# Fused attention layer on one core: the last query block's second-chunk scores, maxima and exponentials taken per map, and the exponentials moved ahead of the evictions

## The chip, the cores and the metric

One core of a Trainium2 chip. The metric is the device time of one execution in microseconds (us); lower is better. Engines: TensorE (PE; PEld is its weight load), VectorE (DVE), ScalarE (ACT), GpSimd (POOL) and SyncE (SP, which only issues transfers). Each engine works through its own queue in order and waits on counters (semaphores) that other instructions raise.

## The reference, cut to what matters

A layer of width 1024 on 1024 tokens, float32. Branch A is differential attention: 8 heads, each with two score maps over the same keys, and the output uses the difference of the two softmaxes. Branch B is windowed attention; gates, an output projection, layer norms and an MLP follow.

```
s = einsum('bqhmd,bkhmd->bhmqk', qb, k) * scale + bias   # m = 0, 1: the two maps
s = where(mask, s, NEG_INF)                              # a query block of 128 rows sees keys up to its own end
p = softmax(s)
attn = p[:, :, 0] - lam * p[:, :, 1]
o = einsum('bhqk,bkhe->bqhe', attn, v)
```

## The kernel before

**Stages.** The kernel normalises x, projects it, runs branch A (about 69 us to 515 us of the span), branch B (to about 700 us), then gates, output projection and MLP. Every float32 product is made of parts: a matrix is cut into a high part (ACT) and a low part (DVE or POOL), and three matmuls add up (`three`, L586 to L590). The projections of the next head run inside the attention of the present one, so that TensorE always has matmuls.

**Branch A.** For head h the loop runs over 8 query blocks i of 128 rows; `step = 8h + i`. Block i has (i+1)*128 keys, in one chunk of at most 512 keys (i < 4) or two (i >= 4). For each chunk c and map m one *unit* of scores is formed in one of three PSUM banks, used in turn; the order of units is chunk by chunk, and the two maps in each chunk. A bank is reused when `scores_read` has counted the unit three before it. Between them stands a written-out list of projection half-groups: `HALVES[i]` of them in block i, each 12 matmuls of 512 columns; block 7 has one.

What each engine does in block 7, in its order:

- **TensorE** (L681 to L715): `block_a(0)`, the two units of chunk 0 (L694, two matmuls each); the half-group (L588 to L590); `block_a(1)`, the two units of chunk 1; the transposes of block 6's probabilities (L614, seven 128x128 tiles in two batches, b0 and b1); block 5's product with the values, `attend_a` (L677, L678). Then block 0 of the next head: its scores, a half-group, and the transposes of block 7's probabilities, which wait for `probs_ready` from VectorE (L708).
- **VectorE** (L1533 to L1585): for chunk 0 two reductions (L1551, a custom operation that adds the bias, writes the scores to SBUF and gives the row maximum; a small read of the accumulator follows each); then `combine(step - 1)`, block 6's difference of maps (L1525, L1526, and L1529 once per chunk); then chunk 1's two reductions; then the maximum over chunks (L1561) and its negative (L1562), for both maps at once, which raises `max_ready`. Next `batch_lo` (L1387), the low parts of block 6's transposed probabilities, b0 and b1, which needs ACT's high parts; `sum_halves` (L1516) for block 5. Then the next head's block 0: a memset, two reductions, L1562, and only then `combine` of block 7, whose L1529 raises `probs_ready`.
- **ScalarE** (L1021 to L1048): in block 7 first `group_hi`, the eviction of the finished projection (L921 for the value projection; L917 in the last head, where the group belongs to branch B); then `batch_hi` (L898), the high parts of block 6's transposed probabilities, b0 and b1; then `exp_a` (L1015), which waits for `max_ready` and takes both maps' exponentials with their row sums; then `out_rows` of block 5 (L1004, L1007 and the store of an earlier row, L996). Blocks 0 to 3 take `exp_a` first instead.
- **GpSimd**: the low parts of the weights (L1239), the bias of the next head (L1247), and at the change to branch B two small copies and a memset (L1276, L1283).

After the last head, branch B's first step needs the low part of a query projection (`qk_lo`, L1409, after ACT's L917) before its scores (`scores_b`, L625) can start.

Of the kernel before, what the change touches and what calls it, by code (L numbers as in the profile page):

```python
# [9 lines left out]
ALU = mybir.AluOpType  # L10
# [6 lines left out]
NT = SEQ // P  # L17
# [3 lines left out]
A_HEADS = 8  # L21
# [77 lines left out]
SCORE = {s: n for n, s in enumerate(SCORES)}  # L99
# [29 lines left out]
def program(nc, x, ln_in_g, ln_in_b, rel_bias, w_in, lambda_q1, lambda_k1, lambda_q2, lambda_k2, subln_g, sinks,  # L129
# [6 lines left out]
    with ExitStack() as ctx:  # L136
# [80 lines left out]
        mx = small[:, 42:50].rearrange("p (s m c) -> p s m c", s=2, m=2)  # L217
        neg_max = small[:, 50:54].rearrange("p (s m) -> p s m", s=2)
# [366 lines left out]
        def _(pe):  # L585
# [95 lines left out]
            for h in range(A_HEADS):  # L681
                at = 0
                for i in range(NT):
                    if i == 0:
                        pe.wait_ge(freed_dve, freed(False, LAST[TILE[("ka", h)]]))
                        pe.wait_ge(q_doubled, h + 1)
                    def block_a(c):
                        keys = slice(c * HALF, min((c + 1) * HALF, (i + 1) * P))
                        for m in range(2):
                            unit = SCORE[("a", h, i, m, c)]  # L690
                            if unit >= 3:
                                pe.wait_ge(scores_read, unit - 2)
                            for part in range(2):
                                mm = pe.matmul(SC[unit % 3][:, 0:keys.stop - keys.start], q_a[h % 2][m][part][:, i * P:(i + 1) * P],  # L694
                                               k_a[h % 2][m][:, keys], start=part == 0, stop=part == 1)
                            mm.then_inc(scores_done, 1)

                    block_a(0)
                    step = h * NT + i
                    for piece in range(HALVES[i]):  # L700
                        group(*ORDER[6 * (h + 1) + at // 2], range(at % 2 * 4, at % 2 * 4 + 4))
                        at += 1
                        if piece == 0:
                            if i >= 4:
                                block_a(1)
                            if step >= 1:
                                for b in range(1 + (step - 1) % NT // 4):
                                    pe.wait_ge(probs_ready, probs_count(step - 1) + b + 1)  # L708
                                    transposes(("pa", (step - 1) // NT, (step - 1) % NT, b))
                            if step >= 2:  # L710
                                attend_a((step - 2) // NT, (step - 2) % NT)
                            if i == 1:
                                pe.wait_ge(freed_act, freed(True, LAST[TILE[("va", h)]]))
                                for b in range(2):
                                    transposes(("va", h, b))  # L715
# [166 lines left out]
        def _(act):  # L882
# [127 lines left out]
                    store_rows(n - 1)  # L1010

            def exp_a(h, i):
                act.wait_ge(max_ready, h * NT + i + 1)
                for m in range(2):
                    e = act.activation(s_a[:, i % 2, m, 0:(i + 1) * P], s_a[:, i % 2, m, 0:(i + 1) * P], ACT.Exp,  # L1015
                                       bias=neg_max[:, i % 2, m:m + 1], accum_out=sums[:, i % 2, m:m + 1])
                e.then_inc(exp_done, 1)
# [3 lines left out]
            for h in range(A_HEADS):  # L1021
                at = 0
                for i in range(NT):
                    step = h * NT + i
                    if i < 4:
                        exp_a(h, i)
                    for piece in range(HALVES[i]):
                        done = ORDER[6 * (h + 1) + at // 2] if at % 2 else None
                        if done and i != 1:
                            group_hi(*done)  # L1030
                        at += 1
                        if piece == 0:
                            if step >= 1:
                                for b in range(1 + (step - 1) % NT // 4):
                                    batch_hi(("pa", (step - 1) // NT, (step - 1) % NT, b))
                            if i >= 4:
                                exp_a(h, i)
                            if i == 1:
                                for b in range(2):
                                    batch_hi(("va", h, b))  # L1040
                                group_hi(*done)
                    if step >= 2:
                        out_rows(step - 2, (step - 2) // NT, (step - 2) % NT)
                    if i == 5 and h < A_HEADS - 1:
                        double_queries(h + 1)
                    splits_at = (1, 4, 5) if h == A_HEADS - 1 else (1, 4, 6)
                    if i in splits_at:
                        split_weights(3 * (h + 1) + splits_at.index(i) + 1)  # L1048
# [19 lines left out]

            for s in range(B_STEPS):
                slot, first = s % 2, 0 if s % NT else CHUNK  # L1070
                act.wait_ge(max_ready, A_HEADS * NT + s + 1)
                act.wait_ge(sink_set, s + 1)
                for c in range(4):
                    e = act.activation(s_b[:, slot, c, first:193], s_b[:, slot, c, first:193], ACT.Exp,
                                       bias=neg_max4[:, slot, c:c + 1], accum_out=sums4[:, slot, c:c + 1])
                e.then_inc(exp_done, 1)
                if s == 0:
                    for b in range(2):
                        batch_hi(("pa", A_HEADS - 1, NT - 1, b))
                    out_rows(A_HEADS * NT - 2, A_HEADS - 1, NT - 2)  # L1080
                if s == 1 or s % 2 == 0 and 2 <= s < B_STEPS - 4:
                    group_hi(*ORDER[B_GROUP + s // 2])
                if s == 1:
                    out_rows(A_HEADS * NT - 1, A_HEADS - 1, NT - 1)
                    store_rows(A_HEADS * NT - 1)
                    act.wait_ge(v_zero, 2)
                    for b in range(2):
                        batch_hi(("vb", 0, b))
                if s >= B_STEPS - 2:
                    act.wait_ge(yb_lo, 1)  # L1090
                    gate_raw(TILE[("gb", 0)], s - (B_STEPS - 2))
                if s >= 1:
                    probs_hi(s - 1)
                if s >= 2:
                    o_rows_b(s - 2)
                if s % NT in (1, 3):
                    split_weights(TILE[("qb", 0)] + s // NT * 2 + s % NT // 2 + 2)
                if s == B_STEPS - 4:
                    yb_high(0, B_STEPS - 5)
# [275 lines left out]
        def _(dve):  # L1375
            ticks = [0]

            def link(ins):
                ticks[0] += 1
                ins.then_inc(dve_chain, 1)  # L1380
                dve.wait_ge(dve_chain, ticks[0])
# [151 lines left out]
            for h in range(A_HEADS):  # L1533
# [4 lines left out]
                for i in range(NT):  # L1538
# [6 lines left out]
                    for c in range(chunks):  # L1545
                        for m in range(2):
                            lo, hi = c * HALF, min((c + 1) * HALF, (i + 1) * P)
                            n = SCORE[("a", h, i, m, c)]
                            dve.wait_ge(scores_done, n + 1)
                            off = (NT - 1 - i) * P  # L1550
                            dve.tensor_tensor_reduce(out=s_a[:, slot, m, lo:hi], in0=SC[n % 3][:, 0:hi - lo],  # L1551
                                                     in1=bias_a[:, h % 2, off + lo:off + hi], scale=1.0, scalar=MASKED,
                                                     op0=ALU.add, op1=ALU.max, accum_out=mx[:, slot, m, c:c + 1]).then_inc(scores_read, 1)
                        if c == 0 and i > 4:
                            combine(step - 1)
                        if c == 0 and late is not None:
                            qk_lo(*late)
                            late = None
                    dve.wait_ge(scores_read, SCORE[("a", h, i, 1, chunks - 1)] + 1)
                    if chunks == 2:  # L1560
                        link(dve.tensor_tensor(mx[:, slot, :, 0], mx[:, slot, :, 0], mx[:, slot, :, 1], ALU.max))  # L1561
                    dve.tensor_scalar(neg_max[:, slot, :], mx[:, slot, :, 0], -1.0, None, ALU.mult).then_inc(max_ready, 1)  # L1562
                    if i == 0 and h:
                        combine(step - 1)
                    for piece in range(HALVES[i]):
# [302 lines left out]
```

## Time and profile before

| | |
|---|---|
| median of 3 runs | 1809.54 us (1808.69 to 1810.73) |
| profiled execution | 1807.46 us, of which the span from first to last instruction is 1805.7 us |
| busy share of the span | PE 98%, PEld 82%, DVE 60%, ACT 41%, POOL 37% |
| mean granted TensorE clock | 0.997 |
| chain of work that ended last | PE 88%, DVE 4%, ACT 3%, POOL 2%, issue 2% |

The page gives the busy time of each engine, the chain that ended last and the costliest groups of instructions. TensorE is busy nearly throughout, so what counts is the time that it stands still, and which instruction ends each standstill. A matmul of 512 columns is recorded with about 390 ns, but matmuls overlap: the next one starts about 0.23 us after it. Starts, not durations, give TensorE's pace.

### The profile page before, as it was taken

What the parts mean: (1) busy time and instruction counts of PE and PEld (TensorE: products, weight loads), DVE (VectorE), ACT (ScalarE), POOL (GpSimd) and SP (SyncE); (2) the same over time, 40 slices, a digit from 0 to 9 for tenths busy, and PEclk for the clock granted to TensorE, in tenths of its full rate; (3) what the DMA queues carried; (4) which work ended last, traced back from release to release, by engine and by line L of the source; (5) the groups of instructions that cost most, each with busy time, mean ns of one, the idle gap of its engine ahead of it and who ended that gap; (6) DMA issues with size and microseconds to landing.
All of it is one profiled execution on the core that took longest, in us unless ns stands there. A gap on an engine that the chain in (4) does not pass through costs nothing.

```text
span 1805.7 us, 25434 instructions
## 1 busy us (share of the span) xinstructions
PE 1766.9 (98%) x8815; PEld 1476.3 (82%) x8815; DVE 1085.4 (60%) x2356; ACT 743.5 (41%) x1592; POOL 661.9 (37%) x662
## 2 busy tenths in 40 slices
PE   6999999999999999999999999999999999999998
PEld 4788888888878888888888888788888888888886
DVE  6477777777665553102423574777666667777667
ACT  5466666666556665210221132322233333222232
POOL 4311111121134443222222240555556656555570
PEclk9999999999999999999999999999999999999999
DMA  7311111111121101134232430211211111211212
GB/s 256 127 36 38 44 37 48 37 46 36 34 52 35 33 24 36 47 94 148 97 105 93 152 117 1 82 47 48 68 46 46 46 46 46 69 47 46 65 39 94
DMA packets 143399, 117.91 MB, mean 65 GB/s; under 512 B 23556, under 2 KB 130252, under 8 KB 143308
## 3 DMA queue, kind: packets, MB, share of 16 engines
q1 hardware_dynamic: 134092, 112.52, 20.3%
q10 hardware_dynamic: 9216, 4.20, 0.8%
q8 instruction: 54, 0.88, 0.2%
q14 instruction: 37, 0.30, 0.1%
HBM read 99.88 MB, written 21.53 MB: 67 GB/s over the span
## 4 chain that ended last, share of the span: by engine, by line
PE 88%; DVE 4%; ACT 3%; POOL 2%; issue 2%; DMA 0%; DVEq 0%; ACTq 0%; POOLq 0%
PE bank L588 26%; PE bank L590 26%; PE bank L589 26%; PE bank L614 4%; PE bank L694 3%; PE bank L677 2%; POOL w_lo L1239 1%; PE bank L625 1%; DVE mix L1551 1%; ACT mix L1015 1%; PE bank L678 1%; POOL hT_lo L1262 1%; ACT w_hi L892 1%; DVE mix L1529 0%; DVE small L1416 0%
## 5 line engine op out<-in xcount | busy, mean ns | idle before, releaser
L588 PE MATMUL bank<-hT_hi,w_hi 128*128 128x512 f32 x1296 | 515.1, 397 | 9.5 <-POOL w_lo L1239 4.9
L590 PE MATMUL bank<-hT_hi,w_lo 128*128 128x512 f32 x1296 | 506.8, 391 | 0.0
L589 PE MATMUL bank<-hT_lo,w_hi 128*128 128x512 f32 x1296 | 505.9, 390 | 0.0
L1239 POOL TENSOR_TENSOR w_lo<-w_raw,w_hi 128x256 fp32r<-128x256 f32 x260 | 185.5, 745 | 611.7 <-ACT w_hi L892 611.6
L588 PEld LDWEIGHTS bank<-hT_hi,w_hi 128*128 128x128 f32 x1296 | 244.1, 188 | 64.7 <-POOL hT_lo L1262 7.9
L590 PEld LDWEIGHTS bank<-hT_hi,w_lo 128*128 128x128 f32 x1296 | 243.9, 188 | 52.4
L589 PEld LDWEIGHTS bank<-hT_lo,w_hi 128*128 128x128 f32 x1296 | 244.3, 189 | 47.5
L588 PE MATMUL bank<-y_hi 128*128 128x512 f32 (+1 forms) x548 | 205.9, 376 | 0.8 <-issue 0.8
L589 PE MATMUL bank<-y_lo,y_hi 128*128 128x512 f32 (+1 forms) x548 | 203.2, 371 | 0.0
L590 PE MATMUL bank<-y_hi,y_lo 128*128 128x512 f32 (+1 forms) x548 | 203.2, 371 | 0.0
L1329 POOL TENSOR_TENSOR y_lo<-y_full,y_hi 128x512 fp32r<-128x512 f32 x98 | 131.8, 1373 | 165.9 <-ACT y_hi L1174 165.9
L1737 DVE SCALAR_TENSOR_TENSOR y_full<-bank,y_full 128x512 f32<-128x512 f32 x64 | 44.3, 692 | 187.0 <-ACT y_full L1171 187.0
L1772 DVE TENSOR_TENSOR res<-res,bank 128x512 f32<-128x512 f32 x208 | 132.5, 677 | 0.0
L1333 POOL TENSOR_TENSOR y_lo<-y_full,y_hi 128x512 fp32r<-128x512 f32 x98 | 125.5, 1306 | 16.7 <-DVE y_full L1740 16.7
L1551 DVE CUSTOM_DVE_ANT_0 mix<-bank,aux 128x512 f32<-128x512 f32 (+2 forms) x192 | 99.1, 552 | 48.6 <-PE bank L694 48.1
L1325 POOL TENSOR_TENSOR w_lo<-w_raw,w_hi 128x1024 fp32r<-128x1024 f32 x31 | 79.8, 2575 | 122.1 <-ACT w_hi L1166 122.1
L588 PEld LDWEIGHTS bank<-y_hi 128*128 128x128 f32 x548 | 103.0, 188 | 18.9 <-issue 1.2
L589 PEld LDWEIGHTS bank<-y_lo,y_hi 128*128 128x128 f32 x548 | 103.1, 188 | 17.8
L590 PEld LDWEIGHTS bank<-y_hi,y_lo 128*128 128x128 f32 x548 | 103.0, 188 | 17.8
L1174 ACT ACTIVATE y_hi<-y_full 128x512 fp32r<-128x512 f32 x98 | 54.2, 620 | 147.4 <-DVE y_full L1740 147.4
L1015 ACT ACTIVATE mix<-mix,small 128x256 f32<-128x256 f32 (+7 forms) x128 | 98.2, 769 | 37.7 <-DVE small L1562 36.9
L1740 DVE TENSOR_TENSOR y_full<-y_full 128x512 f32<-128x512 f32 x112 | 111.2, 1013 | 2.1
(202 smaller groups left out, 2992.3 us busy)
## 6 DMA issues: line engine op xcount, KB each, us to landing
w_raw<-in_w_in_dram SPq DMA_DIRECT2D x100, 256.0 KB, 3.3
w_raw<-in_w_ff_dram SPq DMA_DIRECT2D x64, 256.0 KB, 4.1
y_full<-in_w_ff_dram SPq DMA_DIRECT2D x32, 512.0 KB, 3.8
bias_rows<-bias_line SPq DMA_DIRECT2D x3, 1536.0 KB
res<-in_x_dram SPq DMA_DIRECT2D x8, 512.0 KB, 6.5
x_spill<-res SPq DMA_DIRECT2D x8, 512.0 KB, 6.0
o_spill<-o_buf ACTq DMA_DIRECT2D x64, 64.0 KB, 1.6
w_raw<-in_w_branch_b_dram SPq DMA_DIRECT2D x16, 256.0 KB, 3.9
```

Source lines behind the costliest of these rows:

```text
L588: pe.matmul(bank, lhs[0], rhs[0], start=start, stop=False)
L589: pe.matmul(bank, lhs[0], rhs[1], start=False, stop=False)
L590: return pe.matmul(bank, lhs[1], rhs[0], start=False, stop=stop)
L614: mm = pe.transpose(TR[n % 2][:, at * P:(at + 1) * P], src, ident[:, :])
L1015: e = act.activation(s_a[:, i % 2, m, 0:(i + 1) * P], s_a[:, i % 2, m, 0:(i + 1) * P], ACT.Exp, bias=neg_max[:, i % 2, m:m + 1], accum_out ...
L1239: ins = pool.tensor_tensor(w_tile(n, 1)[:, at:at + 2], w_raw[:, at:at + 2, :], w_tile(n, 0)[:, at:at + 2].bitcast(F32), ALU.subtract)
L1325: pool.tensor_tensor(w[1][:, n % 2], w_raw[:, :, :], w[0][:, n % 2].bitcast(F32), ALU.subtract).then_inc(w_lo_done, 1)
L1329: pool.tensor_tensor(w2[1][:, slot, :], w2_full[:, slot, :], w2[0][:, slot, :].bitcast(F32), ALU.subtract).then_inc(w2_lo, 1)
L1333: pool.tensor_tensor(u[1][:, slot, :], u_full[:, slot, :], u[0][:, slot, :].bitcast(F32), ALU.subtract).then_inc(u_lo, 1)
L1551: dve.tensor_tensor_reduce(out=s_a[:, slot, m, lo:hi], in0=SC[n % 3][:, 0:hi - lo], in1=bias_a[:, h % 2, off + lo:off + hi], scale=1.0, sc ...
L1740: dve.tensor_tensor(blocks[:, dst, :], blocks[:, a, :], blocks[:, b, :], op).then_inc(signal, 1)
L1772: ins = dve.tensor_tensor(total, total, bank, ALU.add)
```

## The change

In block 7 of each head: TensorE takes the unit of map 0 of chunk 1 ahead of the half-group, that of map 1 behind it as before. VectorE makes the maximum and its negative per map, right behind each map's chunk-1 reduction, so L1561 and L1562 are issued twice with one column each in place of once with two; `max_ready` now counts two per block, and ScalarE waits for it map by map in block 7. ScalarE takes `exp_a` of block 7 ahead of `group_hi` and both `batch_hi`. Nothing else moves: `combine(step - 1)` stays between the two chunks.

```diff
-                    def block_a(c):
+                    def block_a(c, maps=range(2)):
...
-                        for m in range(2):
+                        for m in maps:
...
                     block_a(0)
+                    if i == NT - 1:
+                        block_a(1, [0])
...
                             if i >= 4:
-                                block_a(1)
+                                block_a(1, range(i == NT - 1, 2))
...
             def exp_a(h, i):
-                act.wait_ge(max_ready, h * NT + i + 1)
                 for m in range(2):
+                    act.wait_ge(max_ready, 2 * (h * NT + i) + (m + 1 if i == NT - 1 else 2))
...
-                    if i < 4:
+                    if i < 4 or i == NT - 1:
                         exp_a(h, i)
...
-                            if i >= 4:
+                            if 4 <= i < NT - 1:
                                 exp_a(h, i)
...
-                act.wait_ge(max_ready, A_HEADS * NT + s + 1)
+                act.wait_ge(max_ready, 2 * A_HEADS * NT + s + 1)
...
+                            if c and i == NT - 1:
+                                dve.wait_ge(scores_read, n + 1)
+                                link(dve.tensor_tensor(mx[:, slot, m, 0:1], mx[:, slot, m, 0:1], mx[:, slot, m, 1:2], ALU.max))
+                                dve.tensor_scalar(neg_max[:, slot, m:m + 1], mx[:, slot, m, 0:1], -1.0, None, ALU.mult).then_inc(max_ready, 1)
                         if c == 0 and i > 4:
                             combine(step - 1)
...
-                    dve.wait_ge(scores_read, SCORE[("a", h, i, 1, chunks - 1)] + 1)
-                    if chunks == 2:
-                        link(dve.tensor_tensor(mx[:, slot, :, 0], mx[:, slot, :, 0], mx[:, slot, :, 1], ALU.max))
-                    dve.tensor_scalar(neg_max[:, slot, :], mx[:, slot, :, 0], -1.0, None, ALU.mult).then_inc(max_ready, 1)
+                    if i < NT - 1:
+                        dve.wait_ge(scores_read, SCORE[("a", h, i, 1, chunks - 1)] + 1)
+                        if chunks == 2:
+                            link(dve.tensor_tensor(mx[:, slot, :, 0], mx[:, slot, :, 0], mx[:, slot, :, 1], ALU.max))
+                        dve.tensor_scalar(neg_max[:, slot, :], mx[:, slot, :, 0], -1.0, None, ALU.mult).then_inc(max_ready, 2)
```

## Rows read from the trace of the kernel before

**Rows 1.** The page, busy time, share of the span and instructions of each engine.
```profile
PE 1766.9 (98%) x8815; PEld 1476.3 (82%) x8815; DVE 1085.4 (60%) x2356; ACT 743.5 (41%) x1592; POOL 661.9 (37%) x662
```

**Rows 2.** Waits, 69 to 540 us: engine, tile, line, releaser: us, times, longest.
```profile
PEld bank L614 <- DVE mix L1529: 5.8, 14, 0.8
PE bank L588 <- POOL w_lo L1239: 4.9, 8, 0.6
```

**Rows 3.** Timeline of PE, block 7 of a head and block 0 after: start, us.
```profile
340.87 0.39 PE L694 MATMUL bank<-y_hi 128*128 128x512 f32 x1
...
344.50 0.39 PE L694 MATMUL bank<-y_hi 128*128 128x512 f32 x1
...
350.54 0.39 PE L590 MATMUL bank<-hT_hi,w_lo 128*128 128x512 f32 x1
351.00 1.21 PE L614 MATMUL bank<-ident,mix 128*128 128x128 f32 x7
```

**Rows 4.** Timeline of DVE, the same stretch.
```profile
342.86 0.16 DVE L1525 RECIPROCAL small<-small 128x2 f32<-128x2 f32 x1
...
345.53 0.68 DVE L1551 CUSTOM_DVE_ANT_0 mix<-bank,aux 128x512 f32<-128x512 f32 x1
...
346.14 0.68 DVE L1551 CUSTOM_DVE_ANT_0 mix<-bank,aux 128x512 f32<-128x512 f32 x1
...
347.06 0.17 DVE L1562 TENSOR_SCALAR small<-small 128x2 f32<-128x2 f32 x1
347.13 1.15 DVE L1387 TENSOR_TENSOR y_lo<-bank,y_lo 128x512 fp32r<-128x512 f32 x2
...
349.26 0.58 DVE L1562 TENSOR_SCALAR small<-small 128x2 f32<-128x2 f32 x1
...
350.19 1.42 DVE L1529 SCALAR_TENSOR_TENSOR mix<-mix,small 128x512 f32<-128x512 f32 x2
```

**Rows 5.** Timeline of ACT, the same stretch.
```profile
344.69 0.60 ACT L921 ACTIVATE aux<-bank 128x512 f32<-128x512 f32 x1 [3.06 <-PE bank L590]
346.04 0.98 ACT L898 ACTIVATE y_lo<-bank 128x512 fp32r<-128x512 f32 x2 [0.75 <-PE bank L614]
347.26 1.15 ACT L1015 ACTIVATE mix<-mix,small 128x1024 f32<-128x1024 f32 x1 [0.24 <-DVE small L1562]
...
348.41 1.14 ACT L1015 ACTIVATE mix<-mix,small 128x1024 f32<-128x1024 f32 x1
...
349.54 0.39 ACT L1004 ACTIVATE o_buf<-o_buf,small 128x128 f32<-128x128 f32 x1
```

**Rows 6.** First of seven boundaries between heads: timeline of DVE, chain of waits.
```profile
120.73 0.68 DVE L1551 CUSTOM_DVE_ANT_0 mix<-bank,aux 128x512 f32<-128x512 f32 x1
```
```profile
126.46 0.66 PE bank L614 x4
```

**Rows 7.** Last of the seven boundaries between heads: the same two views.
```profile
457.70 0.68 DVE L1551 CUSTOM_DVE_ANT_0 mix<-bank,aux 128x512 f32<-128x512 f32 x1
```
```profile
463.11 0.66 PE bank L614 x4
```

**Rows 8.** Timelines of DVE, POOL and PE where branch B begins.
```profile
513.42 0.69 DVE L1551 CUSTOM_DVE_ANT_0 mix<-bank,aux 128x512 f32<-128x512 f32 x1 [0.56 <-PE bank L694]
...
514.97 1.82 DVE L1562 TENSOR_SCALAR small<-small 128x2 f32<-128x2 f32 x1
515.04 1.75 DVE L1409 SCALAR_TENSOR_TENSOR y_lo<-bank,y_hi 128x512 fp32r<-128x512 f32 x1
```
```profile
514.92 0.95 POOL L1283 MEMSET y_hi<- 128x1024 f32 x1
515.81 0.95 POOL L1283 MEMSET y_lo<- 128x1024 f32 x1
```
```profile
516.87 0.33 PE L625 MATMUL bank<-y_hi 64*128 64x128 f32 x2 [0.93 <-DVE y_lo L1409]
```

**Rows 9.** PE's longest standstill near branch A; stretches: us, busy PE, PEld, DVE, ACT, POOL, clock, DMA.
```profile
69.47 0.44 PE L694 MATMUL bank<-y_hi 128*128 128x128 f32 x1 [2.92 <-ACT y_hi L930]
```
```profile
69.00:73.00 4.00, 3.52 (x11) 3.03 (x12) 1.50 (x8) 1.21 (x5) 0.00 (x0) 0.57 0.61 219
...
515.00:519.00 4.00, 3.07 (x27) 2.63 (x26) 3.73 (x16) 2.47 (x4) 1.76 (x2) 1.00 0.06 16
```

## The prediction

> **What bounds the kernel now.** I began with the busy times of the page: TensorE is busy for 98% of the span [rows 1], so a change helps only if it removes time in which TensorE stands still, and hurts if it makes it stand. Next I read who ends TensorE's standstills in branch A. The list of waits shows little: TensorE waits for low parts of weights once per head, 0.6 us at most, and its weight load waits 14 times for the combined probabilities of L1529 [rows 2]. That is two batches at each of the seven boundaries between heads. Only this second kind touches block 7, so I read one such boundary engine by engine in the timelines.
>
> The reader is to see three things there. First, TensorE is almost saturated: its last projection matmul starts at 350.54, the next could start about 0.23 us later, at 350.77, and the transposes of block 7's probabilities start at 351.00 [rows 3]. The stall to be won is 0.23 us per boundary. Second, VectorE reduces chunk 1 of block 7 at 345.53 although it ended chunk 0 at 342.86: the 2.67 us between them are `combine` of block 6 [rows 4]. Third, ScalarE does its evictions at 344.69 and 346.04, in time that it would otherwise spend waiting for the maxima, and starts the exponentials at 347.26 [rows 5].
>
> **The change, part by part.** I count from the start of map 0's chunk-1 reduction, 345.53 in this boundary.
>
> *TensorE's order.* The unit of map 0 moves ahead of 12 matmuls; the number of matmuls and the end of block 7 stay. Its bank was read in block 6, so nothing waits. Its scores are there some 2.7 us earlier (344.50 against about 341.8, [rows 3]), but VectorE is in `combine` until 345.53 and takes them no earlier than now. Worth nothing by itself.
>
> *Maxima per map.* Today the second reduction starts at 346.14 and the negative maximum is out at 347.06 + 0.17 = 347.23, 1.09 us later [rows 4]. With one column the small operations have no row of their own; between nothing (wholly hidden) and one full extra pair (1.09 − 0.61 = 0.48 us of VectorE time, where 0.61 is the distance of two reductions) I take the full 0.48. So map 0's maximum is ready at +1.09, and map 1's, one reduction and pair later, at about +2.1. Nobody else waits for these 0.48 us: what follows on VectorE will wait for ScalarE, below.
>
> *Exponentials first on ScalarE.* Exponential 0 starts at +1.12, exponential 1 follows 1.15 later at +2.27 (its maximum is ready before), and the next instruction 1.13 later at +3.40 [rows 5]. Today the exponentials end at 349.54, +4.01, so they gain 0.6 us. Behind them now stand the evictions: the value copy starts at +3.40 instead of 344.69 (−0.84), and the high parts of block 6's probabilities start after about 0.55 us of it, at +3.95, instead of 346.04 (+0.51). Both are 3 to 4 us later. No transfer is among the moved instructions; the row store (L996) stays behind them with `out_rows`, and SyncE's loads and GpSimd's weight parts are paced by other work. The late value copy itself harms nobody: its bank is wanted two blocks later.
>
> *What is late next.* VectorE's `batch_lo` needs those high parts. The first takes 0.60 [the 512-column copy of rows 5], so `batch_lo` starts at +4.58 instead of 347.13 (+1.60); the second is ready by about +4.93 (0.98 us for both) and doesn't delay it. Behind `batch_lo` in VectorE's queue stand `sum_halves`, the next head's block 0 and then `combine` of block 7, so this wait is passed on whole. From `batch_lo` to the first L1529 it is 350.19 − 347.13 = 3.06 us today; 0.41 of it is one L1562 that took 0.58 in place of 0.17 [rows 4] beside a GpSimd copy that would then be over, which leaves 2.65. So L1529 starts at +7.23, and the transposes 0.81 later (351.00 − 350.19, [rows 3, 4]) at +8.04. Today they start at +5.47. **This boundary loses 2.6 us**, and TensorE stands still from 350.77 (+5.24) for 2.8 us.
>
> In the first boundary the transposes start at 126.46 − 120.73 = +5.73 [rows 6], in the last at 463.11 − 457.70 = +5.41 [rows 7]; measured against +8.04 they lose 2.3 and 2.6 us. Seven boundaries at 2.5 us make **17.5 us**. The steps could be off by 0.4 us each way, 15 to 20.
>
> *The change to branch B.* Here TensorE already waits 0.93 us for L1409, which is held until 516.79, as is L1562, while GpSimd's memsets run [rows 8]. L1409 now waits for an eviction behind the exponentials. If map 1's maximum escapes the memsets, L1409 starts as they end and takes about 0.69 us (a 512-column reduction of that length stands in rows 8): +0.65 us. If it is held to 516.79, exponential 1 (1.13), the eviction (0.6) and L1409 (0.69) follow in a row, and TensorE starts at about 519.3: +2.5 us. No row decides; I take the middle, **1.6 us**.
>
> *TensorE's clock.* In the longest standstill near branch A, 2.92 us, TensorE afterwards ran at a granted clock of 0.57 on average over 4.00 us, that is mostly at the lower level of 1.2 GHz; after the 0.93 us standstill the clock stayed at 1.00, 2.4 GHz [rows 9]. The new standstills of 2.8 us lie next to the first. One such fall costs (1 − 0.57) × 3.52 us of busy time = 1.5 us; as the first transposes after the stall go at VectorE's pace anyway, I take 1.3. Between no fall and eight, 0 to 12 us, I take six falls, nearest to that one row but not wholly trusting it: **8 us**. The Trainium skill, "TensorE: Matmul & The Clock Gate", section "HAM oscillation — how this bites in real kernels", says that a loop which lets TensorE wait in every pass can be throttled anew in every pass; that would make it eight falls, the upper end just named. The trace agrees with it in that one fall after 2.92 us.
>
> **The sum.** 17.5 + 1.6 + 8 = 27 us. The profiled execution took 1807.46 us (span 1805.7), so about 1834.5; the median of the runs shown lies 2.1 us above that execution, so some 1836, of which I give **1835 us**. About 0.2%, 3.6 us, is what a measurement of this kernel can tell from no change.
>
> **The rivals.**
>
> *The clock holds.* The stalls come as worked out but TensorE stays at 2.4 GHz: 1809.5 + 17.5 + 1.6 = 1828.6. For it: only one standstill of this length is in the trace, and it lies where transfers were heavy and no projection ran. Against it: that one did lose the clock. Chance 0.22.
>
> *The exponentials gain what they were moved for.* If VectorE reduced map 0's chunk 1 at 342.86, ahead of `combine`, everything above would come 2.67 us earlier: transposes at +5.37 against the +5.24 at which TensorE is ready, and the stalls of today (0.23 seven times, and at best the 0.93 at branch B) would shrink. The most to be had is 2.5 us, 1807. The point that decides is where `combine` of block 6 stands, and in the diff it stays between the chunks; the rival needs VectorE's order to differ from what I read, or the evictions' delay to be taken up by slack that I overlooked between `batch_lo` and L1529. Against it: those instructions stand in one queue, with 0.23 us to spare on TensorE. Chance 0.05, nearly all of it within 0.2%.
>
> *More than one stall per boundary.* If ScalarE's and VectorE's pile-up also reaches block 1 of the next head, another 1 to 2 us is lost seven times: 1845 to 1850. Against it: both work in the shadow of TensorE's stall and are free again when it ends (ScalarE at about +7.7, transposes at +8.04). Chance 0.08.
>
> My forecast keeps 0.65. Its own range is 1826 to 1844; down to the first rival's lower bound (15 us of stalls, no fall: 1826) and up towards the third, the range is 1825 to 1845. Slower by over 0.2%: 0.95; within 0.2%: 0.035; faster by over 0.2%: 0.015.
>
> **What would show it.** In the changed profile: exponentials of block 7 starting about 1.1 us after map 0's chunk-1 reduction; ScalarE's L921 behind them instead of 3 us before; VectorE's first L1387 waiting for L898; TensorE's list of waits showing L614 held by L1529 seven times for 2.5 to 3 us; L625 waiting longer than 0.93 us; a granted clock below 1.00 after most of these. I am wrong if L921 and L898 still come before the exponentials' end without delay, if chunk 1 is reduced before `combine`, or if TensorE's new standstills are under 1 us; the clock term is wrong if it stays at 1.00 after stalls of 2.5 us and more.

## The result and the profile after

The changed kernel takes **1836.6 us** (median of 4 runs, 1835.34 to 1837.49) against 1809.77 us for the kernel before on the same chip: a ratio of 1.0148, 95% interval 1.0130 to 1.0165, so 26.8 us or 1.5% slower. The prediction was 1835 us, range 1825 to 1845. The profiled execution took 1835.34 us, its span is 1833.6 us, 27.9 us longer than that of before.

Page of the changed kernel: busy time of each engine, and the chain that ended last by engine.

```profile
PE 1774.4 (97%) x8815; PEld 1483.6 (81%) x8815; DVE 1082.7 (59%) x2372; ACT 743.5 (41%) x1592; POOL 661.0 (36%) x662
...
PE 78%; DVE 8%; ACT 6%; issue 4%; POOL 3%; DMA 0%; DVEq 0%; SPq 0%; ACTq 0%; POOLq 0%
```

TensorE has the same 8815 matmuls as in [rows 1] and 7.5 us more busy time: the work is the same, some of it ran at the lower clock. The other 20 us are standstill. The waits of TensorE over the whole span say where (engine, tile, line, releaser: us, times, longest):

```profile
PE bank L614 <- DVE mix L1531: 18.9, 8, 2.7
...
PE bank L625 <- DVE y_lo L1411: 1.6, 1, 1.6
...
PE bank L588 <- POOL y_lo L1311: 1.2, 1, 1.2
```

L1531 is the line that was L1529. Before, it held the weight loads ([rows 2]), 0.8 us at the longest, and the transposes themselves for only 0.3 us at the longest, as this line of the same list of before says:

```profile
PE bank L614 <- DVE mix L1529: 0.8, 3, 0.3
```

Now it holds the transposes for up to 2.7 us. Here is the first boundary between two heads, engine by engine (start us, us, instruction, idle time before it and its releaser). First VectorE:

```profile
120.24 0.68 DVE L1553 CUSTOM_DVE_ANT_0 mix<-bank,aux 128x512 f32<-128x512 f32 x1
...
121.15 0.15 DVE L1559 TENSOR_SCALAR small<-small 128x1 f32<-128x1 f32 x1
121.22 0.68 DVE L1553 CUSTOM_DVE_ANT_0 mix<-bank,aux 128x512 f32<-128x512 f32 x1
...
122.14 0.15 DVE L1559 TENSOR_SCALAR small<-small 128x1 f32<-128x1 f32 x1
124.71 1.15 DVE L1389 TENSOR_TENSOR y_lo<-bank,y_lo 128x512 fp32r<-128x512 f32 x2 [2.42 <-ACT y_lo L900]
...
127.47 1.41 DVE L1531 SCALAR_TENSOR_TENSOR mix<-mix,small 128x512 f32<-128x512 f32 x2
```

ScalarE in the same stretch:

```profile
121.34 1.15 ACT L1017 ACTIVATE mix<-mix,small 128x1024 f32<-128x1024 f32 x1 [5.00 <-DVE small L1559]
...
122.49 1.14 ACT L1017 ACTIVATE mix<-mix,small 128x1024 f32<-128x1024 f32 x1
...
123.62 0.58 ACT L923 ACTIVATE aux<-bank 128x512 f32<-128x512 f32 x1
124.10 0.96 ACT L900 ACTIVATE y_lo<-bank 128x512 fp32r<-128x512 f32 x2
```

And TensorE:

```profile
125.24 0.39 PE L590 MATMUL bank<-hT_hi,w_lo 128*128 128x512 f32 x1
128.28 1.32 PE L614 MATMUL bank<-ident,mix 128*128 128x128 f32 x8 [2.65 <-DVE mix L1531]
```

Counted from the first chunk-1 reduction at 120.24: the exponentials start at +1.10 and +2.25, the evictions only then, at +3.38 and +3.86. ScalarE now waits 5.00 us for the first maximum where it used to do them ([rows 5]). `batch_lo` (now L1389) waits 2.42 us and starts at +4.47, L1531 at +7.23, the transposes at +8.04; before, they started at +5.73 in this boundary ([rows 6]). The gap between the last projection matmul and the transposes, less the 0.227 us at which matmuls follow each other here, is the standstill: 2.81 or 2.82 us in each of the seven boundaries, 19.7 us in all. In the trace of before the seven are between 0.18 and 0.50 us and add up to 2.28 us.

TensorE's clock in five of the seven stretches behind these standstills (us, busy PE, PEld, DVE, ACT, POOL with counts, granted clock, DMA share, GB/s):

```profile
188.00:192.00 4.00, 4.00 (x23) 4.00 (x22) 2.49 (x7) 1.13 (x3) 0.00 (x0) 0.57 0.01 4
248.00:252.00 4.00, 3.99 (x30) 3.62 (x29) 3.13 (x11) 1.94 (x5) 0.00 (x0) 1.00 0.00 0
307.00:311.00 4.00, 4.00 (x22) 4.00 (x23) 2.42 (x7) 1.36 (x3) 0.00 (x0) 0.58 0.02 4
427.00:431.00 4.00, 4.00 (x20) 3.83 (x19) 3.17 (x10) 1.26 (x4) 0.00 (x0) 0.57 0.07 20
485.00:492.00 7.00, 6.11 (x28) 6.01 (x29) 4.49 (x12) 2.56 (x9) 0.00 (x0) 0.51 0.00 0
```

Four of the seven standstills were followed by 1.2 GHz, three by 2.4 GHz as before (248 stands for them; the stretches behind the first and the fifth standstill are at 1.00 too). Adding 1 − clock over stretches of 1 us gives 8.54 us: about 1.7 us for each of three falls, and twice that for the one at 485. This counts clock that was lost, whether or not TensorE had work for it; what it cost in time is worked out next.

**The account.** The first 76 us, which the change doesn't touch, differ between profiles (last section). So I count the rest from the first 512-column reduction of head 0's block 6, the one that waits for L694 at 107.94 in before and 107.45 after: 1697.8 us to the end before, 1726.2 after, **+28.4**. Of that 19.7 − 2.3 = 17.4 are standstills at the boundaries, 0.7 the longer wait at L625 (1.59 against 0.93, [rows 8]), 0.3 a wait of transpositions for L1531 in branch B, 1.2 the wait of L588 for L1311 in the list above, which the list of before doesn't have, and 1.5 the longer waits of L588 for the weights' low parts (4.9 us in [rows 2], 6.6 over the whole span now; 1.5 is the difference from that reduction on). That makes 21.1 and leaves 7.3 for the lower clock, less than the 8.5 of the count. Part of the gap is plain: the fall at 485 began at 485.17, while TensorE stood still until 485.89, so 0.36 us of the count lie inside a standstill. The rest was not looked for.

### The profile page after: what moved, and what is told of

Its sections match the earlier page's. It is cut to its first block, busy times and chain, and to the rows that moved or that the text cites. A ratio compares the mean times of both kernels' runs of the same rounds, so it can differ in the third digit from the quotient of the medians.

```text
span 1833.6 us, 25506 instructions
## 1 busy us (share of the span) xinstructions
PE 1774.4 (97%) x8815; PEld 1483.6 (81%) x8815; DVE 1082.7 (59%) x2372; ACT 743.5 (41%) x1592; POOL 661.0 (36%) x662
## 4 chain that ended last, share of the span: by engine, by line
PE 78%; DVE 8%; ACT 6%; issue 4%; POOL 3%; DMA 0%; DVEq 0%; SPq 0%; ACTq 0%; POOLq 0%
PE bank L588 24%; PE bank L590 23%; PE bank L589 23%; PE bank L614 3%; ACT mix L1017 2%; DVE mix L1553 2%; POOL w_lo L1241 2%; PE bank L677 2%; PE bank L694 1%; PE bank L625 1%; POOL hT_lo L1264 1%; DVE mix L1531 1%; DVE y_lo L1411 1%; DVE small L1528 1%; DVE y_lo L1389 1%
## 5 line engine op out<-in xcount | busy, mean ns | idle before, releaser
L588 PE MATMUL bank<-hT_hi,w_hi 128*128 128x512 f32 x1296 | 515.6, 398 | 10.0 <-POOL w_lo L1241 6.6
L588 PEld LDWEIGHTS bank<-hT_hi,w_hi 128*128 128x128 f32 x1296 | 244.3, 189 | 65.5 <-POOL w_lo L1241 8.0
L588 PE MATMUL bank<-y_hi 128*128 128x512 f32 (+1 forms) x548 | 205.9, 376 | 0.8 <-issue 0.8
L588 PEld LDWEIGHTS bank<-y_hi 128*128 128x128 f32 x548 | 103.0, 188 | 18.9 <-issue 1.2
```

Of the source, the lines that this page charges most:

```text
L588: pe.matmul(bank, lhs[0], rhs[0], start=start, stop=False)
```

## The experiments

All ratios are to the kernel before on the same chip; its median was 1808.51 us beside the first four experiments, 1810.36 beside the next three and 1809.52 beside the last two. *Standstill* is the sum over the seven boundaries, *clock lost* the sum of 1 − clock from 76 to 760 us, *tail* the time from that reduction of block 6 to the end, less the 1697.8 us of before; all three are from the profile. What an edit changes is shown against the changed kernel or the kernel before, as said.

| kernel | median us | ratio, 95% interval | standstill | clock lost | tail |
|---|---|---|---|---|---|
| before | 1809.77 | | 2.3 | 0 | 0 |
| the change | 1836.6 | 1.0148 [1.0130, 1.0165] | 19.7 | 8.5 | +28.4 |
| e1_act_back | 1812.42 | 1.0016 [1.0006, 1.0025] | 4.5 | 0 | +3.7 |
| e2_act_only | 1845.91 | 1.0206 [1.0185, 1.0227] | 23.5 | 15.4 | +38.4 |
| e3_pe_back | 1837.73 | 1.0159 [1.0126, 1.0193] | 19.7 | 5.1 | +25.9 |
| e4_fill | 1831.0 | 1.0115 [1.0098, 1.0132] | filled | 1.7 | +22.5 |
| e5_exp0_first | 1821.1 | 1.0064 [1.0048, 1.0080] | 11.8 | 1.7 | +12.7 |
| e7_after_combine_early | 1822.47 | 1.0074 [1.0057, 1.0091] | 12.4 | 3.4 | +16.3 |
| e6_combine_early | 1805.26 | 0.9976 [0.9967, 0.9986] | 0.0 | 0 | −2.2 |
| e8_combine_only | 1806.93 | 0.9986 [0.9976, 0.9995] | 0.0 | 0 | −2.5 |
| e6b_again | 1805.28 | 0.9981 [0.9971, 0.9990] | 0.0 | 0.7 (76 to 78 us) | −3.0 |

**Only ScalarE's order undone** (against the changed kernel):

```diff
-                    if i < 4 or i == NT - 1:
+                    if i < 4:
                         exp_a(h, i)
...
-                            if 4 <= i < NT - 1:
+                            if i >= 4:
                                 exp_a(h, i)
```

> The change with ScalarE's order put back (evictions, then the exponentials of block 7); TensorE's order and the maxima per map stay. Theory (the cost is the evictions that wait behind the exponentials): time close to before, 1809.5 to 1812.5 us; the extra pair of small VectorE operations delays batch_lo by about 0.4 us per boundary, at most 2.6 us in all; TensorE's standstills ahead of block 7's transposes 0.2 to 0.9 us, no fall of its clock there. Rival (the maxima per map, or the unit moved on TensorE, carry the cost): 1830 us or more.

It took 1812.42 us, 0.16% above before: of the 26.8 us only some 4 remain. The timelines of ScalarE and TensorE in the first boundary, where the first reduction of chunk 1 is at 123.32:

```profile
122.94 0.60 ACT L923 ACTIVATE aux<-bank 128x512 f32<-128x512 f32 x1 [3.52 <-PE bank L590]
123.83 0.98 ACT L900 ACTIVATE y_lo<-bank 128x512 fp32r<-128x512 f32 x2 [0.29 <-PE bank L614]
124.70 1.15 ACT L1017 ACTIVATE mix<-mix,small 128x1024 f32<-128x1024 f32 x1
```

```profile
129.44 0.66 PE L614 MATMUL bank<-ident,mix 128*128 128x128 f32 x4 [0.72 <-DVE mix L1531]
```

The evictions are back ahead of the exponentials, and the transposes at +6.12, 1.92 us earlier than with the change and 0.39 later than before. The order on ScalarE is the loss. The other two parts together cost the 2.2 us by which the seven standstills still exceed those of before; they win back 0.93, as L625 no longer waits. Longer waits of L588, 1.4 us for the weights' low parts and 1.1 for L1311, make up the rest of the 3.7 us in the tail, to 0.2 us.

**Only ScalarE's order changed** (against the kernel before):

```diff
-                    if i < 4:
+                    if i < 4 or i == NT - 1:
                         exp_a(h, i)
...
-                            if i >= 4:
+                            if 4 <= i < NT - 1:
                                 exp_a(h, i)
```

> The kernel before with ScalarE's order alone changed (the exponentials of block 7 ahead of the evictions, both maxima at once as before). Theory: worse than the change, since the exponentials start at +1.73 in place of +1.10 after map 0's chunk-1 reduction: transposes at about +8.67, standstills of 3.4 us, 22 us for seven boundaries, about 3.5 us where branch B begins, 8 to 15 us of lower clock; 1843 to 1850 us. Rival (the maxima per map carry the cost): 1809 us.

1845.91 us, 2.1% slower, so this part alone is worse than the whole. Waits of TensorE from 90 us on:

```profile
PE bank L614 <- DVE mix L1529: 22.3, 7, 3.2
...
PE bank L625 <- DVE y_lo L1409: 4.5, 1, 4.5
```

Each standstill is 3.35 us, 0.54 longer than with the change: with the maxima taken for both maps at once the first exponential and the evictions start 0.64 us later (+1.74 and +4.02 against +1.10 and +3.38), and most of it reaches TensorE. The maxima per map do what they are for, but only take the edge off a loss that the order makes. At the start of branch B the wait is 4.5 us, not the 3.5 expected, and past the upper bound of the prediction's term for branch B (0.93 + 2.5 = 3.4): L1562 is held by the memsets again (1.82 us), and both exponentials, not one, start only behind it. Five of the seven standstills lost the clock, and one more behind L625.

**Only TensorE's order undone** (against the changed kernel):

```diff
-                    if i == NT - 1:
-                        block_a(1, [0])
...
-                                block_a(1, range(i == NT - 1, 2))
+                                block_a(1)
```

> The change with TensorE's order put back (both units of chunk 1 behind the half-group). Theory: VectorE takes map 0's unit no earlier than the end of combine in either order, so nothing changes at the seven boundaries: transposes again at +8.04, 1836 to 1838 us (up to 1 us more where branch B begins). Rival (the moved unit costs something by itself): 1830 us or less.

1837.73 us (1830.68 to 1842.49), and a wait for L1529 that is, to the digit, that of the changed kernel's list:

```profile
PE bank L614 <- DVE mix L1529: 18.9, 8, 2.7
...
PE bank L625 <- DVE y_lo L1409: 2.2, 1, 2.2
```

At the seven boundaries, scores earlier by the length of a half-group are worth nothing, since VectorE takes them no earlier. Where branch B begins they are worth 0.6 us: L625 waits 2.2 us here and 1.6 with the change. There VectorE is through with `combine` before the scores arrive and waits 0.56 us for them, in this run (at 537.79) as in before ([rows 8]); with the change it doesn't wait.

**The standstill filled.** Ten matmuls of other operands into a bank that is free, ahead of the transpositions that wait, at each of the seven boundaries (against the changed kernel):

```diff
+                            if i == 0 and h:
+                                n = SCORE[("a", h, 1, 0, 0)]
+                                pe.wait_ge(scores_read, n - 2)
+                                for rep in range(10):
+                                    pe.matmul(SC[n % 3][:, :], q_a[h % 2][0][0][:, 0:P], k_a[h % 2][0][:, 0:HALF], start=True, stop=True)
```

> The change with ten extra matmuls of 512 columns in each of the seven standstills, into a score bank that the next block overwrites (2.3 us at full pace, in 2.8 us of standstill; their result is not used). Theory (part of the loss is TensorE's clock, lowered after a standstill): the clock stays at 1.00 at the seven boundaries and the time falls by about 8.5 us to 1828 us although 70 matmuls are added. Rival (the slow stretches after the standstills have another cause): 1836 us, or up to 1852 us if the matmuls add their 16 us.

TensorE in the first boundary, and the granted clock behind three boundaries and at the start of branch B:

```profile
128.69 2.43 PE L712 MATMUL bank<-y_hi,q_odd 128*128 128x512 f32 x10
131.51 0.66 PE L614 MATMUL bank<-ident,mix 128*128 128x128 f32 x4 [0.39 <-DVE mix L1536]
```

```profile
131.00:135.00 4.00, 3.61 (x29) 3.21 (x29) 3.21 (x8) 1.42 (x4) 0.00 (x0) 1.00 0.00 0
190.00:194.00 4.00, 3.67 (x28) 3.39 (x29) 3.21 (x9) 1.25 (x3) 0.00 (x0) 1.00 0.01 4
249.00:253.00 4.00, 3.79 (x29) 3.47 (x30) 3.21 (x9) 1.23 (x3) 0.00 (x0) 1.00 0.00 0
539.00:544.00 5.00, 5.00 (x24) 4.03 (x24) 4.62 (x18) 2.46 (x12) 0.00 (x0) 0.66 0.05 13
```

The transposes come at +8.04 (123.47 to 131.51) as with the change: the extra matmuls shift nothing. But the clock stays at 1.00 behind all seven boundaries, and a kernel with 70 more matmuls is faster: by 5.9 us in the tail (28.4 − 22.5), where the clock lost fell by 6.8, and by about 6 us in the ratios to before (1.0148 against 1.0115; the ends of their intervals just touch, so the profile carries this reading more than the medians). I had expected 1828 us; a fall that remained, behind L625, is 1.7 of the 3 us missing. So the lower clock is a real part of the loss, and idleness of TensorE at the boundary brings it on.

**One exponential ahead, one behind** (against the changed kernel; `exp_a` takes the maps as an argument, and raises `exp_done` with map 1):

```diff
-                        exp_a(h, i)
+                        exp_a(h, i, [0] if i == NT - 1 else range(2))
...
-                            if 4 <= i < NT - 1:
-                                exp_a(h, i)
+                            if i >= 4:
+                                exp_a(h, i, [1] if i == NT - 1 else range(2))
```

> The change with ScalarE's order in block 7 as: exponential of map 0, evictions, exponential of map 1. Theory (the loss is the time that the evictions wait, one for one): evictions 1.13 us earlier, transposes at about +6.9 instead of +8.04, standstills of 1.7 us, 9.5 us for seven boundaries; 1819 us if the clock holds, up to 1827 us if it falls as often as in the change. Rival (VectorE's combine of block 7 waits for the exponentials, not for the evictions): no gain or a loss, 1836 us or more.

ScalarE in the first boundary:

```profile
122.64 1.15 ACT L1017 ACTIVATE mix<-mix,small 128x1024 f32<-128x1024 f32 x1 [5.01 <-DVE small L1560]
...
123.79 0.57 ACT L923 ACTIVATE aux<-bank 128x512 f32<-128x512 f32 x1
124.27 0.96 ACT L900 ACTIVATE y_lo<-bank 128x512 fp32r<-128x512 f32 x2
125.11 1.16 ACT L1017 ACTIVATE mix<-mix,small 128x1024 f32<-128x1024 f32 x1
```

Taking one exponential of 1.15 us from ahead of the evictions brings the transposes from +8.04 to +6.92 (121.53 to 128.45), 1.12 us; each standstill shrinks to 1.68 us. What stands ahead of the evictions is passed on to TensorE one for one: this is the mechanism, measured by taking half of it away.

**The change with `combine` of block 6 ahead of block 7's reductions** (against the changed kernel):

```diff
+                    if i == NT - 1:
+                        combine(step - 1)
...
-                        if c == 0 and i > 4:
+                        if c == 0 and 4 < i < NT - 1:
```

> The change with combine of block 6 put ahead of chunk 0 of block 7 on VectorE. Theory: exponential 0 starts some 1.5 us before the old point, but map 1's scores come from TensorE only behind the half-group, so exponential 1 starts at about +1.1 instead of +2.2 and the evictions gain about 1.1 us: standstills of 1.7 us, 1819 to 1827 us. Rival (combine alone keeps the change from its gain, as the second rival of the prediction had it): standstills of 0.1 us, 1807 to 1809 us.

VectorE in a later boundary, and TensorE's transposes there:

```profile
349.77 0.69 DVE L1555 CUSTOM_DVE_ANT_0 mix<-bank,aux 128x512 f32<-128x512 f32 x1
...
352.41 0.69 DVE L1555 CUSTOM_DVE_ANT_0 mix<-bank,aux 128x512 f32<-128x512 f32 x1 [1.56 <-PE bank L694]
...
355.77 1.16 DVE L1389 TENSOR_TENSOR y_lo<-bank,y_lo 128x512 fp32r<-128x512 f32 x2 [2.28 <-ACT y_lo L900]
```

```profile
359.34 0.66 PE L614 MATMUL bank<-ident,mix 128*128 128x128 f32 x4 [1.62 <-DVE mix L1531]
```

The first reduction is now early, but the second waits 1.56 us for map 1's scores, which TensorE forms only behind the half-group; the second exponential, and the evictions behind it, wait with it. The standstills are 1.77 us: 1.04 us better, not the 2.67 that the prediction's second rival counted on.

**Both: one exponential ahead, and `combine` first** (the last two diffs together, against the changed kernel):

> Both: combine of block 6 ahead of chunk 0 of block 7, and on ScalarE the exponential of map 0, the evictions, the exponential of map 1. Theory: the evictions stand within about 1 us of where they were before the change and batch_lo is no later than 347.2 on the old scale, so the standstills are under 0.5 us and the clock holds: 1807 to 1811 us, no difference from before that can be measured. Rival (the exponential of map 0 still pushes the evictions, or the early combine delays chunk 0): 1812 to 1820 us.

ScalarE and TensorE in one boundary:

```profile
342.14 1.15 ACT L1017 ACTIVATE mix<-mix,small 128x1024 f32<-128x1024 f32 x1 [2.45 <-DVE small L1562]
...
343.28 0.58 ACT L923 ACTIVATE aux<-bank 128x512 f32<-128x512 f32 x1
344.10 0.98 ACT L900 ACTIVATE y_lo<-bank 128x512 fp32r<-128x512 f32 x2 [0.24 <-PE bank L614]
344.96 1.15 ACT L1017 ACTIVATE mix<-mix,small 128x1024 f32<-128x1024 f32 x1
```

```profile
348.59 0.39 PE L590 MATMUL bank<-hT_hi,w_lo 128*128 128x512 f32 x1
348.82 1.03 PE L614 MATMUL bank<-ident,mix 128*128 128x128 f32 x8
```

Exponential 0 now fills time in which ScalarE waited, the evictions wait for TensorE alone (0.24 us), and the transposes follow the last projection matmul at its own pace of 0.23 us. No boundary stands still, L625 no longer waits, and at 1805.26 us it beats both kernels: 0.24% under before, and below the 1807 to 1811 us that I had expected.

**The kernel before with `combine` first, and nothing else** (the diff of e7, made to the kernel before), and beside it the kernel with both edits once more:

> The kernel before with one edit: combine of block 6 ahead of chunk 0 of block 7 on VectorE. Theory (TensorE's small standstills of before, 2.3 us at the seven boundaries and 0.9 us where branch B begins, come from VectorE being late in block 7): chunk 1 is reduced as its scores arrive, batch_lo starts about 0.4 us earlier, the standstills shrink to 0.5 us or less in all; 1806 to 1808 us, 1.5 to 3 us under before, a little over the run with both edits (1805.3 us). Rival (it is the exponential of map 0 ahead of the evictions that gained in that run): no difference from before.

> The run with both edits again, beside the one with the early combine alone on the same chip. Theory: standstills of zero at the seven boundaries again, 3 to 5 us under before, and at most 2 us under the early combine alone. Rival (the first result was a matter of that chip): no difference from before.

1806.93 us, 0.14% under before; the repetition gives 1805.28, 0.19% under. The list of waits of TensorE's matmuls, 90 to 560 us, for the early `combine` alone:

```profile
PE bank L588 <- POOL w_lo L1239: 5.2, 9, 0.6
PE bank L614 <- DVE y_lo L1387: 1.3, 1, 1.3
PE bank L625 <- DVE y_lo L1409: 0.9, 1, 0.9
```

L1529 is gone from it (weight loads still wait for it, 0.2 us at the longest), and the boundaries' standstill is 0.02 us in all. I had also expected the wait at L625 to shrink; it stays at 0.9. So the 2.3 us that there were to win come from moving `combine`, without the change. Whether the change adds to that stays open: the medians differ by 1.7 us in its favour, the tails (−2.5 against −2.2 and −3.0) do not.

## Why the prediction was right

- **The steps of a boundary** came out to 0.1 us: exponentials at +1.10 and +2.25 (predicted +1.12, +2.27), evictions at +3.38 and +3.86 (+3.40, +3.95), `batch_lo` at +4.47 (+4.58), L1531 at +7.23 (+7.23), transposes at +8.04 (+8.04), in all seven. 17.4 us were lost, against 17.5. That L1531 agrees to the digit is luck: `batch_lo` came 0.11 us early, and the stretch from it to L1531 took 2.76 us in place of 2.65. Undoing ScalarE's order (e1) and taking half of the delay away (e5) show that this queue is the cause.
- **The moved unit is worth nothing** at the boundaries, as e3 shows; at branch B it is worth 0.6 us, which the prediction had at nothing.
- **The per-map maxima** cost 0.37 us of VectorE ahead of the second reduction (121.22 − 120.24 = 0.98 in place of 0.61), under the 0.48 taken. That nothing else waits longer for them was too simple. L588's wait for the weights' low parts is 6.2 to 6.6 us in the eight profiles of kernels with the per-map maxima, and 4.9 to 5.2 in before, e2 and e8, which lack them. These 1.5 us were in no part of the working. The wait is longer already at 103.9 us, before block 7 of the first head has run, so VectorE's time in block 7 is not the reason; what is stays open.
- **Branch B's start**: 1.6 us predicted, 0.7 measured at L625 and 0.3 just behind it. The step that was mis-sized is the choice between two bounds. The lower one was right, because map 1's one-column L1559 escaped GpSimd's memset (0.15 us, where the two-column form took 1.82 in [rows 8]) and only L1411 waits for its eviction. It was close: L1559 starts at 540.45, the memset (now L1285) at 540.56.

```profile
540.45 0.15 DVE L1559 TENSOR_SCALAR small<-small 128x1 f32<-128x1 f32 x1
542.42 0.69 DVE L1411 SCALAR_TENSOR_TENSOR y_lo<-bank,y_hi 128x512 fp32r<-128x512 f32 x1 [1.81 <-ACT y_hi L919]
```

- **The clock**: 8 us predicted, 7.3 left by the account (8.5 by the count), by two errors that cancel. I took six falls of 1.3 us; there were four, three of about 1.7 and one of 3.4 by the count. The Trainium skill, "TensorE: Matmul & The Clock Gate", section "HAM oscillation — how this bites in real kernels", has the clock throttled anew in each pass of a loop whose waits are longer than these; here the clock fell in four passes of seven, so the trace agrees with the mechanism and not with "every". The first rival (the clock holds) is refuted by the trace and by e4.
- **The second rival**, that `combine` ahead of the chunks would bring the transposes to +5.37, rested on a wrong step, and sized its gain by the one boundary that was read (0.23 us, where the seven have 2.28 in all): e7 shows that map 1's scores are then late instead. It becomes true only with exponential 1 behind the evictions (e6), at 1805 us, near the 1807 that it named.
- **The third rival** (a second stall per boundary) did not occur.
- **The sum** came close in part by luck: about 0.6 us too much for branch B and 0.7 too much for the clock stand against 2.7 us of waits that were in no part of the working, the 1.5 above and the 1.2 for L1311. The latter stands in the profile of every experiment too, with 0.5 to 1.4 us, some 540 us behind the end of branch A; its cause was not looked for.

## What to carry to other kernels

When an instruction moves forward in an in-order queue, cost the ones that it pushes back first: here the exponentials gained 0.6 us for a consumer that waited 0.24 us for them in two of seven boundaries and not at all in the others, and the evictions of block 6's probabilities lost 3.35 us (from +0.51 to +3.86) for one that had 0.5 to spare (`batch_lo` moved by 2.87, from +1.60 to +4.47). Before filling an engine's waiting time with something that waits itself, see what used that time. And where a saturated TensorE is made to stand still, its clock may add to the loss, here 7.3 us to 17.4.

## What was not expected of the hardware

Standstills of one length kept the clock in some boundaries and lost it in others: 2.81 us lost it behind four of seven in the change and three of seven in e3, 1.77 us behind one of seven in e7, 1.68 us behind one of seven in e5 (186 us kept it, 475 us didn't):

```profile
186.00:190.00 4.00, 3.87 (x29) 3.54 (x30) 3.21 (x9) 1.30 (x3) 0.00 (x0) 1.00 0.01 4
475.00:479.00 4.00, 3.99 (x25) 3.88 (x24) 2.61 (x8) 1.50 (x3) 0.00 (x0) 0.65 0.00 0
```

In e2 standstills of 3.35 us kept it twice, and the wait of 1.6 us at L625 lost it in e4 and e7 and kept it in the change. The length alone does not decide in these runs; what else does stays open. The loss comes in portions of about 1.7 us, and in the first 76 us, where nothing of block 7 has run yet in any of these kernels, it was 1.7, 3.4 or 5.1 us from one profile to the next (3.4 in before, 1.7 in the change, 5.1 in e3). The differences are nearly as large as the whole gain of the best kernel, so single spans were not compared for it.
